# More places for expert weights, halved last loads and a reordered start in a two-block transformer kernel

### Which function is being tuned?

```python
# first block: swiglu ffn, a mixer (dilated attention + HGRN2), swiglu ffn, on x of 256 x 1024
# second block, DEPTH_2 = 2:
for i in range(DEPTH_2):
    ...                       # i = 0: s5 and pool mixer; i = 1: stick-breaking attention
    x = layer_norm(DEEPNORM_ALPHA * x + mix, ln_mix_g[i], ln_mix_b[i])
    ple = (p[i] @ ple_w_proj[i]) * jax.nn.sigmoid(x @ ple_w_gate[i])
    ffn = grouped_moe(x, router_w, router_bias, moe_w1[i], moe_w3[i], moe_w2[i])
    x = layer_norm(DEEPNORM_ALPHA * x + ffn + ple, ln_ffn_g[i], ln_ffn_b[i])

def grouped_moe(x, router_w, router_bias, w1, w3, w2):     # 16 experts, D_EXPERT = 512, top 2
    ...                       # gates: two experts of the best group for each token
    h = jax.nn.silu(jnp.einsum('td,edf->etf', xt, w1)) * jnp.einsum('td,edf->etf', xt, w3)
    h = h * gates.T[:, :, None].astype(h.dtype)
    return jnp.einsum('etf,efd->td', h, w2)
```

### What was edited?

The change gives the expert blocks two more places, in memory that is free after the last use of the s5 and pool mixer or of the attention; buffers of the expert stage move to make room (silu and h into the used params, y into the x that has been carried). The last four blocks of a run are loaded in halves, both experts' first halves ahead of both second halves, and `down` waits for the second halves ahead of its third chunk. `pe_carry` runs in the first pair's `turn` and no longer in its `spread`. At the start x is loaded in two token tiles, params come behind the first weights, and ScalarE waits for them later. Three idle matmuls ahead of the first transposes go; two come behind them, and two behind the transposes ahead of each router.

```diff
--- before.py
+++ after.py
@@ -18,7 +18,7 @@
 CAP = 64
 RING = 8
 SPLIT = 4
-EXTRA = 2
+EXTRA = 4
 SCOLS = 2048
 GROUPS = 11
 TWO_PI = 2 * math.pi
@@ -106,6 +106,7 @@
 
         ring = sb("ring", (RING + SPLIT) * SCOLS)
         halves = place("halves", mem[0] - (RING + SPLIT) * SCOLS, (RING + SPLIT) * SCOLS, F32R)
+        xs_at = mem[0]
         Xs = sb("Xs", 2048)
         XN = sb("XN", 2048)
         XNr = place("XNr", mem[0] - 2048, 2048, F32R)
@@ -247,11 +248,16 @@
 
 
 
+
+
+        in_halves = {index[("moe", i), "w2", x, h]: 2 * h + x - 14 for i in range(2) for h in range(2) for x in (14, 15)}
+        land_second = [sem(f"land_second{i}") for i in range(4)]
         home, high_home, gone, high_gone, landed = [], [], [], [], []
         latest, landings = [-1] * (RING + SPLIT + EXTRA), [0] * (RING + SPLIT + EXTRA)
         for n in range(len(plan)):
             if n in whole and n - 1 not in whole:
-                latest[RING + SPLIT:] = [n - 1] * EXTRA
+                left = index["sb_out", 3] if ("sb_out", 3) in index and index["sb_out", 3] < n else index["w_glu"]
+                latest[RING + SPLIT:] = [n - 1, n - 1, left, left]
             at = min(range(RING + SPLIT + EXTRA if n in whole else RING), key=lambda s: latest[s])
             home.append(at)
             gone.append(latest[at])
@@ -267,7 +273,7 @@
         land = [sem(f"land{i}") for i in range(RING + SPLIT + EXTRA)]
         high, low, used = signal("w_high"), signal("w_low"), signal("w_used")
 
-        extra = [place(f"extra{i}", at, SCOLS) for i, at in enumerate((xt_at, xt_at + 2048))]
+        extra = [place(f"extra{i}", at, SCOLS) for i, at in enumerate((xt_at, xt_at + 2048, rest + 11520, rest + 13568))]
 
         def place_of(x, s, n):
             if s >= RING + SPLIT:
@@ -318,11 +324,20 @@
             for n, src in enumerate(plan):
                 if gone[n] >= 0:
                     e.wait_ge(*used.at(gone[n]))
+                if n in in_halves:
+                    if in_halves[n] % 2:
+                        for m in (n - 1, n):
+                            e.dma_start(raw_of(m)[:, 0:1024], plan[m][:, 0:1024]).then_inc(land[home[m]], 16)
+                        for m in (n - 1, n):
+                            e.dma_start(raw_of(m)[:, 1024:2048], plan[m][:, 1024:2048]).then_inc(land_second[in_halves[m]], 16)
+                    continue
                 e.dma_start(raw_of(n), src).then_inc(land[home[n]], 16)
-
-
-
-        l_x, l_con, l_par, l_cm, l_out = sem("l_x"), sem("l_con"), sem("l_par"), sem("l_cm"), sem("l_out")
+                if n == 0:
+                    e.dma_start(PR[:, :], a["params"]).then_inc(l_par, 16)
+
+
+
+        l_x, l_con, l_par, l_cm, l_out = [sem("l_x0"), sem("l_x1")], sem("l_con"), sem("l_par"), sem("l_cm"), sem("l_out")
         rs, ss = small(2), small(2)
         mean_sq, root, xn = signal("mean_sq"), signal("root"), signal("xn")
         turned, xt_high, xt_low, x_new = signal("turned"), signal("xt_high"), signal("xt_low"), signal("x_new")
@@ -1722,8 +1737,8 @@
         Pm3 = places_m.rearrange("p (t n) -> p t n", t=2)
         P4 = places_m.rearrange("p (t e c) -> p t e c", t=2, e=16)
         XG = [place(f"gather{i}", at, 2048) for i, at in enumerate((rest + 8448, rest))]
-        gate_parts = place("gate_parts", rest + 14848, 64, F32R).rearrange("p (t n) -> p t n", t=2)
-        LGT = place("logits_t", rest + 14592, 256)
+        gate_parts = place("gate_parts", rest + 15616, 64, F32R).rearrange("p (t n) -> p t n", t=2)
+        LGT = place("logits_t", rest + 15680, 256)
         gate_sig = place("gate_sig", rest, 2048)
         logits, logits_kept, logits_turned = signal("logits"), signal("logits_kept"), signal("logits_turned")
         scores, gated, ple_kept = signal("scores"), signal("gated"), signal("ple_kept")
@@ -1923,10 +1938,10 @@
 
 
         SG3 = place("spreads", rest + 4096, 2048, F32R).rearrange("p (x t) -> p x t", x=8)
-        SL = [place(f"slots_silu{i}", rest + 10496 + 256 * i, 256) for i in range(2)]
-        HM = [place(f"slots_h{i}", rest + 11008 + 256 * i, 256) for i in range(2)]
-        HT4 = [place(f"slots_ht{i}", rest + 11520 + 512 * i, 512).rearrange("p (c n) -> p c n", c=4) for i in range(2)]
-        Y = [[place(f"slots_y{h}{y}", rest + 12544 + 1024 * h + 512 * y, 512, F32R) for y in range(2)] for h in range(2)]
+        SL = [place(f"slots_silu{i}", pr_at + po["bre"][0] + 256 * i, 256) for i in range(2)]
+        HM = [place(f"slots_h{i}", pr_at + po["bim"][0] + 256 * i, 256) for i in range(2)]
+        HT4 = [place(f"slots_ht{i}", rest + 10496 + 512 * i, 512).rearrange("p (c n) -> p c n", c=4) for i in range(2)]
+        Y = [[place(f"slots_y{h}{y}", xs_at + 1024 * h + 512 * y, 512, F32R) for y in range(2)] for h in range(2)]
         XG3 = both(XG, lambda x: x.rearrange("p (k n) -> p k n", k=8))
 
         class Slots:
@@ -1994,6 +2009,9 @@
                         e.wait_ge(*gate_kept.at(i))
                 blk = [whole_weights(e, (s.key, "w2", x, h)) for x in experts(p)]
                 for c in range(4):
+                    if p == 7 and c == 2:
+                        for x in range(2):
+                            e.wait_ge(land_second[2 * h + x], 16 * (i + 1))
                     for x in range(2):
                         r = slice(64 * x, 64 * x + 64)
                         j = mm(e, D[r, :], HT4[p % 2][:, c, r], blk[x][1][:, c, :], c == 0, c == 3)
@@ -2002,11 +2020,6 @@
 
             def spread(p, h):
                 e.wait_ge(*s.y_low.at(p, h))
-                if p == 0 and h == 0:
-                    e.wait_ge(*s.spread_a.at(3))
-                    e.wait_ge(*s.spread_d.at(2))
-                if p == 0:
-                    pe_carry(e, h)
                 for t in range(2):
                     for y in range(2):
                         j = mm(e, banks[2 * t + h][:, :], SG3[:, p, t * 128:t * 128 + 128], Y[h][y], False,
@@ -2048,6 +2061,11 @@
                         spread(p - 1, 0)
                     if n == 1 and p < 8:
                         turn(p, 0)
+                        if p == 0:
+                            e.wait_ge(*s.spread_a.at(3))
+                            e.wait_ge(*s.spread_d.at(2))
+                            for h in range(2):
+                                pe_carry(e, h)
                     elif n == 0 and p >= 1:
                         turn(p - 1, 1)
                     if p < 8:
...
@@ -2169,6 +2187,8 @@
                 e.wait_ge(*f.h.at(p, 1))
                 for x in range(2):
                     blk, W = whole_weights(e, (f.key, "w2", 2 * p + x, h))
+                    if p == 7:
+                        e.wait_ge(land_second[2 * h + x], 16 * (i + 1))
                     for t in range(2):
                         for k in range(4):
                             j = mm(e, banks[2 * t + h][:, :], HTD[p % 2][x][:, k, t * 128:t * 128 + 128], W[:, k, :],
@@ -2260,9 +2280,9 @@
             return e.value_load(flag[0:1, 0:1], min_val=0, max_val=T) < CAP + 1
 
         def sp_program(e):
-            e.dma_start(X3, a["x"]).then_inc(l_x, 16)
+            for t in range(2):
+                e.dma_start(X3[:, t, :], a["x"][:, t, :]).then_inc(l_x[t], 16)
             e.dma_start(CO[:, :], a["consts"]).then_inc(l_con, 16)
-            e.dma_start(PR[:, :], a["params"]).then_inc(l_par, 16)
             sp_stream(e)
             for t in range(2):
                 e.wait_ge(*x_new.at("norm", 3, t))
@@ -2275,8 +2295,8 @@
                     mm(e, P[:, :], ident, CO[:, 0:512], True, True)
 
             e.wait_ge(l_con, 16)
-            idle(3)
             pe_turn(e, "ffn1", XN3, lambda t: xn.at("ffn1", t))
+            idle(2, banks[3])
             pe_ffn(e, ffns[0])
             idle(3)
             e.wait_ge(*mean_sq.at("mix", 1))
@@ -2296,6 +2316,8 @@
                     pe_stick(e)
                 pe_ple_proj(e, i)
                 pe_turn(e, ("moe", i), X3, normed_x(2 * i))
+                e.wait_ge(*ple_kept.at(i))
+                idle(2, banks[3])
                 pe_before_moe(e, i)
                 short, n = choose(e, i), used.n
                 with e.If(short):
@@ -2306,9 +2328,9 @@
                 assert used.n == end
 
         def act_program(e, c):
-            e.wait_ge(l_par, 16)
             act_root(e, "ffn1")
             act_split(e, c, 0)
+            e.wait_ge(l_par, 16)
             act_xt(e, "ffn1", par("n1"))
             act_split(e, c, SPLIT - 1)
             act_ffn(e, c, ffns[0], {1: lambda: (act_constants(e), act_tables(e, c))})
@@ -2348,7 +2370,7 @@
             def add(key, name, last, scale_x, scale_acc, first=0):
                 return lambda t: dve_add(e, key, t, acc_done(name, last, t), scale_x, scale_acc, first)
 
-            dve_rms(e, c, "ffn1", lambda t: e.wait_ge(l_x, 16))
+            dve_rms(e, c, "ffn1", lambda t: e.wait_ge(l_x[t], 16))
             dve_split(e, c, 0)
             dve_xt(e, "ffn1", par("n1"))
             dve_split(e, c, SPLIT - 1)
```

(6 more changed lines are left out.)

### What did one profiled run look like?

One profiled execution on the slowest core, in us unless ns is written; L12 is line 12 of the kernel. 1 busy time (PEld: TensorE's weight loads), 2 busy tenths in 40 slices (PEclk: granted clock), 3 DMA queues, 4 the chain that ended last, 5 costly groups with the idle time before them and its releaser, 6 DMA issues.

```text
span 1304.2 us, 17951 instructions
## 1 busy us (share of the span) xinstructions
PE 1236.0 (95%) x7634; PEld 891.0 (68%) x7634; DVE 607.4 (47%) x814; ACT 473.1 (36%) x643; POOL 206.0 (16%) x207
## 2 busy tenths in 40 slices
PE   6999999999999999999899999977999899999985
PEld 5999997887799999888763443324898673434332
DVE  6654455855676765566751111107466671111103
ACT  5634434656445444324521111104576531111101
POOL 0000000330399992020000000000043000000000
PEclk9999999999999999999999999999999999999998
DMA  9555553541555555424599999998433389999994
GB/s 389 180 188 194 178 181 130 191 160 66 170 170 186 194 184 176 173 99 141 192 384 419 421 421 421 421 420 363 169 106 129 130 324 417 422 420 421 421 420 184
DMA packets 47750, 338.31 MB, mean 259 GB/s; under 512 B 5297, under 2 KB 5297, under 8 KB 7729
## 3 DMA queue, kind: packets, MB, share of 16 engines
q1 hardware_dynamic: 45936, 330.53, 65.9%
q10 hardware_dynamic: 1728, 6.55, 1.3%
HBM read 336.02 MB, written 1.05 MB: 258 GB/s over the span
## 4 chain that ended last, share of the span: by engine, by line
PE 81%; DMA 9%; DVE 7%; ACT 1%; issue 1%; SPq 0%; DVEq 0%; ACTq 0%
PE pb L178 80%; DMA ring<-in_moe_w 6%; DMA extra<-in_moe_w 2%; DVE halves L303 1%; DMA ring<-in_ffn_w 1%; DVE Xs L1525 1%; DVE Xs L397 0%; ACT halves L295 0%; PE pb L1979 0%; DVE SM L1501 0%; DVE Xs L399 0%; PE pb L358 0%; DVE XN L334 0%; DVE Xs L1520 0%; DVE p L1685 0%
## 5 line engine op out<-in xcount | busy, mean ns | idle before, releaser
L303 DVE TENSOR_TENSOR halves<-ring,halves 128x2048 fp32r<-128x2048 f32 (+1 forms) x122 | 285.2, 2353 | 131.0 <-ACT halves L295 130.8
L178 PE MATMUL pb<-XTh,halves 128*128 128x256 f32 x1856 | 338.8, 283 | 6.8 <-DVE XTl L386 4.8
L178 PEld LDWEIGHTS pb<-XTh,halves 128*128 128x128 f32 x1856 | 291.2, 192 | 9.0 <-issue 4.1
L178 PE MATMUL pb<-XTl,halves 128*128 128x256 f32 x928 | 262.3, 283 | 0.0
L295 ACT CAST halves<-ring 128x2048 fp32r<-128x2048 f32 (+1 forms) x122 | 227.5, 1874 | 79.3 <-PE pb L178 75.3
L178 PE MATMUL pb<-ring,gather 128*64 128x512 f32 x896 | 203.7, 596 | 4.9 <-DMA ring<-in_moe_w 4.9
L178 PEld LDWEIGHTS pb<-XTl,halves 128*128 128x128 f32 x928 | 177.8, 192 | 0.9
L178 PE MATMUL pb<-halves,XTh 128*128 128x512 f32 x512 | 159.6, 393 | 1.0 <-DVE XTl L381 1.0
L178 PEld LDWEIGHTS pb<-ring,gather 128*64 128x64 f32 x896 | 62.2, 137 | 118.8 <-issue 117.9
L2109 DVE TENSOR_TENSOR slots_h<-slots_silu,pb 128x256 f32<-128x256 f32 x32 | 13.5, 421 | 241.8 <-ACT slots_silu L2071 241.8
L178 PE MATMUL pb<-ring,slots_ht 128*64 128x512 f32 x448 | 103.8, 605 | 12.0 <-DMA ring<-in_moe_w 11.9
(11 more groups left out here) (357 smaller groups left out, 1399.6 us busy)
## 6 DMA issues: line engine op xcount, KB each, us to landing
ring<-in_moe_w SPq DMA_DIRECT2D x168, 1024.0 KB, 14.4
ring<-in_ffn_w SPq DMA_DIRECT2D x66, 1024.0 KB, 4.9
extra<-in_moe_w SPq DMA_DIRECT2D x24, 1024.0 KB, 14.8
ring<-in_w_tok SPq DMA_DIRECT2D x10, 1024.0 KB, 4.9
ring<-in_ple_gate SPq DMA_DIRECT2D x8, 1024.0 KB, 4.9
ring<-in_w_out SPq DMA_DIRECT2D x4, 1024.0 KB, 4.9
ring<-in_ab_out SPq DMA_DIRECT2D x4, 1024.0 KB, 4.9
ring<-in_sb_v SPq DMA_DIRECT2D x4, 1024.0 KB, 24.6
```

The costliest lines, as they stand in the source:

```text
L178: return e.matmul(out, l, r, start=start, stop=stop, **kw)
L303: e.tensor_tensor(l, raw_of(n), h.bitcast(F32), ALU.subtract).then_inc(*low.mark(n))
```

### How long did it take before?

| | before |
|---|---|
| median of 3 runs | 1306.98 us (1303.52 to 1307.07) |
| profiled execution, its time | 1305.97 us |
| its span | 1304.2 us |
| granted TensorE clock, mean | 0.993 |
| TensorE busy | 1236.0 us (95%) |
| DMA, mean | 259 GB/s |
| chain that ended last | PE 81%, DMA 9%, DVE 7% |
| run of experts i = 0 | about 650 to 892 us |
| run of experts i = 1 | about 1050 to 1294 us |

### What happened to the run time?

The edit hardly moved the run time (-0.4%).

| | before | after |
|---|---|---|
| median | 1307.03 us | 1301.77 us (22 runs each) |
| ratio after to before | | 0.996, 95% interval 0.995 to 0.997 |
| last block of the first run of experts lands, behind that run's first product transposed | 201.35 us | 199.51 us |
| the same for the second run | 203.41 us | 199.81 us |
| last `spread` ends, behind that landing (first, second run) | 6.56, 6.58 us | 5.80, 5.87 us |

The kernel is faster by 5.3 us, where 14 were forecast. The last three lines are read from the landings and the instructions of the traces; "first product transposed" is the start of the first `turn`.

The account below looks back on a forecast made before the run. It took expert-block transfers at 421 GB/s to set the end of each run of experts. Savings of 13.6 us there plus 1.7 at the start, less 1.5 for idle matmuls, gave about 14 us: 1293 us, 1288 to 1299 in 8 of 10 cases.

Parts of the forecast that it names:

- Two more places save two blocks: Start of each run of experts: two blocks land in the queue's empty stretch, 5.0 us less to move per run.
- Loading the last blocks in halves: End of each run of experts: only half of the last 16 matmuls stays behind the last landing, 1.83 of 3.67 us.
- Params behind the first weights: Kernel start: moving 0.71 MB of params behind the first weights brings those weights about 1.7 us forward.
- The idle matmuls ahead of the router: Before each router: four passes take about 3.6 us in a 1.92 us gap; cost counted once, 1.5 us.
- the forecast's sum: Whole kernel: 13.6 us from places and halves in both runs, plus 1.7 at the start, minus 1.5 for idle matmuls.
- The strongest way to the other side: Runs of experts: half blocks and idle matmuls delay releases, costing more than places give; about 1311 us; slower 0.02.

### Why was the prediction wrong?

The forecast was 1293 us; the kernel took 1301.77 us, 5.3 us less than before instead of 14. The main cause is that the two expert blocks which the new places let in early were not free. In the first of the two runs of experts they share the DMA engines with the load of the scale and shift of a layer norm, which stands on the path ahead of the run. The shift took 13.7 us from issue to landing instead of 5.0, VectorE waited 3.9 us for it, and TensorE, idle for 5.65 instead of 1.47 us, resumed at a lowered clock (granted 0.56 from 635 to 640 us; 12 matmuls in 5.19 instead of 3.02 us). With SyncE holding the blocks back until that load had landed, and nothing else changed, the kernel took 1296.16 us: 5.6 us less. The second cause is the earlier place of the 8 matmuls that put the residual into the banks of PSUM: putting them one half pair later gave 1299.03 us, 2.7 us less. Both edits together gave 1293.83 us. So the two account for 7.9 of the 8.7 us that the forecast missed by. These three kernels were timed on another chip, where the kernel before took 1308.19 us; counted from there they gain 12.0, 9.2 and 14.4 us, and the two edits account for 9.1 us. That the kernel with both comes so near the forecast is in part luck, as the smaller terms below missed both ways.

- *Two more places save two blocks, 5.0 us, in each run of experts, because the queue is empty just before.* The size was about right: with the places taken back alone the kernel took 1308.09 us, no better than before, and its runs of experts were 5.9 us longer each than in the changed kernel. The step that failed is that the early blocks would land in the empty stretch and so cost nothing. The stretch of 0 GB/s, from 640 to 645 us in the profile before, is not where they go; after the change the queue is still at 0 GB/s from 650 to 655 us. They were issued at 618.59 and 619.07 us, right behind the block ahead of them in the queue (618.22), and met the load of the layer norm, issued at 621 us. Held back until it had landed, they landed at 626.27 and 630.19 us, still ahead of the run, and the runs of experts took no longer than in the changed kernel (204.97 and 204.61 us against 205.31 and 205.68): the gain at the layer norm was kept to the end.
  The Trainium skill, "DMA: Bandwidth & Descriptors", section "Queues, rings and completion order", states that SyncE and ScalarE each own one row of rings on the same 16 engines, and that an engine goes round the rows that have work, packet by packet. The trace agrees in that the layer norm's loads, of 0.5 MB each, neither went ahead of the blocks nor waited for the end of the queue: from 624 to 632 us 246 of their packets (4 KB) moved beside 269 of the blocks' (8 KB), and the shift landed at 635.06 us, with a block issued 2.6 us behind it (634.88) and ahead of one issued at 629.36 (637.34).
- *The carry.* The prediction put nothing for moving the residual's matmuls into the first pair, and gave no reason. TensorE does the same 8 matmuls in either place, 3.60 us, but in the first pair they stand ahead of 16 matmuls whose two places the queue is waiting for. In the second run the queue then moved 265 GB/s over 5 us, against 429 in the same 5 us of the trace before. One half pair later the one gap of 5.25 us between landings was gone, but two of 3.16 and 3.56 us stood behind the carry's new place, against 2.48 at a full queue; so 2.7 us came back and not the whole loss.
- *Loading the last blocks in halves takes 1.83 us off the end of each run.* It took 0.76 and 0.71 us: the last `spread` ends 5.80 and 5.87 us behind the last landing, before 6.56 and 6.58. TensorE's own chain stood right behind the landings. (The halves themselves cost little: they landed 1.28 us apart, 2.56 us a block instead of 2.48.) The timeline before shows it, with TensorE's idle time in brackets at the two last `down`:

```profile
880.97 3.65 PE L178 MATMUL pb<-ring,slots_ht 128*64 128x512 f32 x16 [0.96 <-DMA ring<-in_moe_w]
884.56 1.20 PE L178 MATMUL pb<-slots_y,spreads 128*128 128x512 f32 x4
885.95 3.65 PE L178 MATMUL pb<-ring,slots_ht 128*64 128x512 f32 x16 [0.20 <-DMA ring<-in_moe_w]
```

  Only 0.96 + 0.20 us of waits were there to be won. After the change the same two wait for ScalarE's copy and for nothing:

```profile
886.62 3.65 PE L179 MATMUL pb<-ring,slots_ht 128*64 128x512 f32 x16 [0.68 <-ACT slots_ht L2093]
890.21 1.20 PE L179 MATMUL pb<-slots_y,spreads 128*128 128x512 f32 x4
891.34 3.65 PE L179 MATMUL pb<-extra,slots_ht 128*64 128x512 f32 x16
```

- *Params behind the first weights bring these 1.7 us forward.* It was 0.9 us: they landed at 10.97 instead of 11.84 us, and the first product of the weights began at 16.15 instead of 17.03 us. The constants, just ahead of them in the queue and now behind x in two loads, landed at 8.51 instead of 7.63 us, which is the rest; that the two loads did this was not tested.
- *The idle matmuls ahead of the router cost 1.5 us.* They cost nothing that the trace shows. Their price was taken from the start of the kernel, 5.36 us for 6 passes; ahead of the second router the four took 1.88 us, less than the gap, in which TensorE then still waited 0.21 us:

```profile
1042.13 1.88 PE L179 MATMUL pb<-CO 128*128 128x512 f32 x4
1044.22 0.36 PE L179 MATMUL pb<-XTh,rwh 128*128 128x256 f32 x1 [0.21 <-DVE XTl L396]
```

  Ahead of the first router the stage behind them was shorter: it took 47.26 us before, from the router's first matmul to the first product transposed, 46.04 in the changed kernel, and 45.72 with the layer norm's load first. Before, the granted clock was 0.74 from 635 to 640 us. But the same gap, 1.93 us, ahead of the second router before was followed by a clock of 1.00, and that stage took 45.73 us without idle matmuls. So that they gave the 1.5 us is not shown; the one trace before may have caught a drop that comes now and then.

Put into the forecast's sum, 13.8 us, what was measured takes off 5.6 for the layer norm's load, 2.7 for the carry, 2.2 for the halves and 0.8 for the start, and adds 3.0 for the idle matmuls: 5.5 us, where 5.3 were measured. That it closes so well is luck: with the first two terms counted from the kernel before on their own chip, 6.8 and 3.9 us, it is 3.1, and half of the last term rests on the clock of one trace. The strongest way to the other side that the prediction named, TensorE releasing places later, did act, but through the carry and not through the idle matmuls. The halves, the order of the start and the idle matmuls were not undone one by one; what they are worth is read from the traces.

### What carries over to other kernels?

A place that lets a transfer start earlier moves it onto whatever else is loading then: look in the trace for small loads on other queues that stand on the path in that stretch, and hold the early transfer back until they have landed. When a queue waits for releases, the order of the same work on the engine that releases is worth time, even if that engine never idles. What an earlier landing can give is bounded by the wait in front of the instruction that uses it, not by that instruction's length.

### What did the runs show of the hardware?

A load of 0.5 MB from ScalarE's queue took 13.7 us from issue to landing with expert blocks of SyncE's queue under way, and 4.6 to 5.0 us in the four kernels in which no expert block was issued ahead of it. Behind a gap of 5.56 us on TensorE the same 12 matmuls took 4.74 us, behind one of 1.48 us 3.03 us. In one execution a gap of 1.93 us was followed by a granted clock of 0.74 over 5 us ahead of the first run of experts and by 1.00 ahead of the second. In one of the six profiles the granted clock was 0.66 over 20 us in which TensorE was busy throughout.
